# Attention layer: where the shared key's rotation, the second key/value phase and the last output chunks stand in the order of work

### What is the reference?

```python
def mla_mixer(h, w_in, q_norm_g, w_qb, kv_norm_g, w_kvb, q_head_g, k_head_g, w_out):
    proj = h @ w_in                                           # (B, S, 384 + 256 + 64)
    c_q, c_kv, k_rope = jnp.split(proj, [MLA_Q_RANK, MLA_Q_RANK + MLA_KV_RANK], axis=-1)
    q = (rms_norm(c_q, q_norm_g) @ w_qb).reshape(B, S, H, MLA_QK_DIM)        # H = 8, 192
    kv = (rms_norm(c_kv, kv_norm_g) @ w_kvb).reshape(B, S, H, MLA_NOPE_DIM + MLA_V_DIM)
    k_nope, v = kv[..., :MLA_NOPE_DIM], kv[..., MLA_NOPE_DIM:]
    k = jnp.concatenate([k_nope, k_rope broadcast over the heads], axis=-1)
    q = rms_norm(q, q_head_g); k = rms_norm(k, k_head_g)      # per head
    # rotary embedding on the last 64 dimensions of q and k
    # per block of 128 queries: logits, mask by chunk of 64 frames, softmax, times v
    return o @ w_out
```

### What was edited?

Three things change place, and no arithmetic is added or dropped. In the projections, `k_rope` of the tile before moves from between block 3 and `q_norm` to between blocks 4 and 5; the sums of the next layer norm go to bank 7 instead of 6, and the last `k_rope` uses banks 6 and 0. In `kv`, the first query unit's stages begin at step 1 in both groups; the transpose and `push` left over from group 0 run in steps 1 and 2 of group 1; the queued output chunks are taken two a step from step 4, and their banks come from the ring of four (2, 3, 4, 0) that keys and values use. Two of the five buffers for squared keys, which share space with the attention output tiles, are claimed at step 3.

```diff
@@ -866,14 +866,14 @@
                     STT(ckvn[:, tt, k, :], psum[:, 3 + k, :], prm[:, P_KVN + k:P_KVN + k + 1], rstd2[:], ALU.mult, ALU.mult,
                         [pb[3 + k], prmb, rstd2b], [ckb[tt]])
 
-            def k_rope(tt):
+            def k_rope(tt, b0, b1):
                 ts = slice(tt * 512, (tt + 1) * 512)
-                pr, prb = bank(7)
+                pr, prb = bank(b0)
                 for b in range(4):
                     MM(pr[:, b:b + 1], sqkr[:, b * 128:(b + 1) * 128], blocks[:, 0:1], True, True, [sqkrb, onesb], [prb],
                        signal=(b == 3))
                 COPY(ssr[:, tt * 4:tt * 4 + 4], pr[:, 0:4], [prb], [ssrb])
-                pr, prb = bank(6)
+                pr, prb = bank(b1)
                 MM(pr, rotb[:], xg[:], True, True, [constb, xgb[0]], [prb])
                 TT(t12[:, 0, :], xg[:], mrope[:, 0, :], ALU.mult, [xgb[0], mropeb], [tb_[0]])
                 TT(t12[:, 1, :], pr, mrope[:, 1, :], ALU.mult, [prb, mropeb], [tb_[1]])
@@ -890,12 +890,13 @@
                 proj(tt, range(0, 3))
                 ACT(sq3[:, 0:3, :], psum[:, 0:3, :], AF.Square, [pb[0], pb[1], pb[2]], [sq3b])
                 proj(tt, [3])
-                if tt > 0:
-                    k_rope(tt - 1)
                 q_norm(tt)
                 if tt < 2:
-                    N.sums(2 + tt, 6)
-                proj(tt, [4, 5])
+                    N.sums(2 + tt, 7)
+                proj(tt, [4])
+                if tt > 0:
+                    k_rope(tt - 1, 7, 6)
+                proj(tt, [5])
                 if tt < 2:
                     N.scale(2 + tt)
                 ACT(sq3[:, 3:5, :], psum[:, 3:5, :], AF.Square, [pb[3], pb[4]], [sq3c])
@@ -904,7 +905,7 @@
                 if tt == 0:
                     N.sq(3, 0, 80.5); N.sq(3, 1, 84.5)
                 kv_norm(tt)
-            k_rope(3)
+            k_rope(3, 6, 0)
             xg = xg0; xgb[0] = ar.buf('m_xg', 14, 1)
             vb = [ar.buf('m_v%d' % i, 55 + i * 65 / 64, 65 / 64) for i in range(16)]
             qnb = [[ar.buf('m_qn%d_%d' % (i, a), 71.5 + 2 * i + a, 1) for a in range(2)] for i in range(3)]
@@ -1024,7 +1025,7 @@
 
             def kv(G):
                 pssk, psskb = bank(1)
-                sqkb = [ar.buf('m_sqk%d' % i, 99.5 + i, 1) for i in range(5)]
+                sqkb = [ar.buf('m_sqk%d' % i, 99.5 + i, 1) for i in range(3)]
                 begun = []
                 rot4 = Rot([2, 3, 4, 0])
 
@@ -1035,14 +1036,20 @@
                     return b
                 prev = []
                 for i in range(16):
-                    for _ in range(2):
+                    if i in (1, 2):
+                        while fins and (i == 2 or len(fins) > 1):
+                            fins.pop(0)[1](rotp)
+                    if i == 3:
+                        sqkb.extend(ar.buf('m_sqk%d' % j, 99.5 + j, 1) for j in (3, 4))
+                    for _ in range(2 if i > 3 else 0):
                         if todo:
-                            todo.pop(0)(roty)
-                    if i >= 1 and not begun and not todo:
+                            todo.pop(0)(rotp)
+                    if i >= 1 and not begun:
                         qchain(8 * G)
                         begun.append(1)
                     if begun:
-                        tick()
+                        if stages:
+                            stages.pop(0)()
                     hl, tt = i // 4, i % 4
                     h = 4 * G + hl
                     ts = slice(tt * 512, (tt + 1) * 512)
@@ -1178,9 +1185,6 @@
                         values(*last)
                     last = (n, hh, jb, k)
                 values(*last)
-                if G == 0:
-                    while fins:
-                        fins.pop(0)[1](None)
             rem = []
             for _, f in fins:
                 rem.append(f)
```

### What does the profiler show before the change?

How to read it: one execution, slowest core, us unless ns; L and a number is a source line. 1 busy time by engine, 2 the same in 40 slices (tenths; PEclk the granted TensorE clock), 3 DMA queues, 4 the chain that set the end, 5 groups by cost and what they waited for, 6 DMA issues and landing times.

```text
span 4059.6 us, 62339 instructions; the slowest of 8 cores (4042.5 to 4059.6 us)
## 1 busy us (share of the span) xinstructions
PE 3833.1 (94%) x20815; PEld 1921.6 (47%) x21200; DVE 2053.1 (51%) x3754; ACT 1593.1 (39%) x2494; POOL 676.9 (17%) x758
## 2 busy tenths in 40 slices
PE   6999999999988889999999999999999888899999
PEld 3455454444435454444454554544444454544444
DVE  3444437737354446727534445476473544467272
ACT  2432334313267564413223333443132666644030
POOL 1233221010011111110022233210000111200100
PEclk8999999999999999999999999999999999999999
DMA  6222123454332121565451221233433322324643
GB/s 157 38 57 57 27 41 49 75 89 69 65 73 64 32 68 22 98 131 110 98 130 27 51 67 24 44 65 62 89 66 66 72 53 48 74 36 75 129 72 85
DMA packets 102710, 279.43 MB, mean 69 GB/s; under 512 B 10752, under 2 KB 11904, under 8 KB 102400
## 3 DMA queue, kind: packets, MB, share of 16 engines
q0 software_dynamic: 57824, 184.84, 26.9%
q1 hardware_dynamic: 44576, 90.58, 7.3%
HBM read 426.64 MB, written 16.78 MB: 109 GB/s over the span
## 4 chain that ended last, share of the span: by engine, by line
PE 86%; issue 4%; ACT 3%; DVE 3%; DMA 2%; POOL 1%; SPq 0%; ACTq 0%; DVEq 0%; POOLq 0%; another core or an unknown queue 0%
PE psum L371 83%; PE psum L1133 2%; ACT m_P L374 1%; DMA ring<-wts 1%; DVE hT L380 1%; DMA xT<-xin 1%; POOL r_u L384 1%; ACT m_sqq L374 0%; SPq L243 0%; DVE m_ot L377 0%; DMA m_rsq<-rstd 0%; ACT rstd L374 0%; ACT n_sq L374 0%; DVE r_ab L377 0%; DVE m_rden L1141 0%
## 5 line engine op out<-in xcount | busy, mean ns | idle before, releaser
L371 PE MATMUL psum<-hT,ring 128*128 128x512 bf16 x7915 | 1784.5, 382 | 41.2 <-DMA ring<-wts 14.7
L371 PEld LDWEIGHTS psum<-hT,ring 128*128 128x128 bf16 x8064 | 790.4, 98 | 1000.2 <-issue 72.3
L377 DVE TENSOR_TENSOR xT<-xT,psum 128x512 f32<-128x512 f32 x512 | 351.0, 687 | 697.4 <-PE psum L371 678.1
L374 ACT ACTIVATE f_c<-psum,prm_s 128x512 f32<-128x512 f32 x352 | 273.3, 777 | 1034.8 <-PE psum L371 1024.2
L380 DVE SCALAR_TENSOR_TENSOR f_c<-psum,prm_s,f_c 128x511 f32<-128x511 f32 x704 | 527.1, 749 | 253.6 <-ACT f_c L374 204.0
L371 PE MATMUL psum<-f_uT,ring 128*128 128x512 bf16 x2766 | 607.4, 379 | 2.6
L243 POOL DMA_DIRECT2D ring<-wts x390 | 208.4, 540 | 2066.1 <-PE psum L371 1961.8
L374 ACT ACTIVATE m_P<-psum,m_rstdk 128x512 bf16<-128x512 f32 (+3 forms) x640 | 386.7, 625 | 151.2 <-PE psum L1133 142.5
L371 PEld LDWEIGHTS psum<-f_uT,ring 128*128 128x128 bf16 x2816 | 275.5, 98 | 332.3
L1133 PE MATMUL psum<-m_v,m_P 128*128 128x129 bf16 x2176 | 235.8, 221 | 19.5 <-DVE m_ot L377 18.2
L371 PE MATMUL psum<-r_u,ring 128*128 128x512 bf16 x976 | 242.9, 379 | 6.9 <-DVE xT L377 2.6
(11 more groups left out here) (108 smaller groups left out, 3022.6 us busy)
## 6 DMA issues: line engine op xcount, KB each, us to landing
ring<-wts POOLq DMA_DIRECT2D x250, 512.0 KB, 6.9
ring<-wts POOLq DMA_DIRECT2D x128, 352.0 KB, 4.7
m_rope<-mrope SPq DMA_DIRECT2D x40, 512.0 KB, 4.1
xT<-xin SPq DMA_DIRECT2D x32, 512.0 KB, 13.9
r_rt<-rrope SPq DMA_DIRECT2D x32, 512.0 KB, 3.9
m_rsq<-rstd SPq DMA_DIRECT2D x128, 128.0 KB, 2.3
xout<-xT SPq DMA_DIRECT2D x32, 512.0 KB, 7.6
ring<-wts POOLq DMA_DIRECT2D x4, 1024.0 KB, 9.0
```

The source lines that it names most:

```text
L371: return kb.op('pe', lambda e: e.matmul(out, lhsT, rhs, start=start, stop=stop), reads, writes, signal)
L374: return kb.op('act', lambda e: e.activation(out=out, in_=in_, func=func, **kw), reads, writes)
L377: return kb.op('dve', lambda e: e.tensor_tensor(out=out, in0=a, in1=b, op=op), reads, writes)
```

### How long did it take before?

| what | value |
|---|---|
| median of 3 runs | 4066.88 us (4060.42 to 4383.11) |
| profiled execution | 4061.21 us |
| its span on the slowest core | 4059.6 us |
| spans of the eight cores | 4042.5 to 4059.6 us |
| mean granted TensorE clock of that core | 0.988 |
| TensorE (PE) matmuls busy | 3833.1 us (94%) |
| VectorE (DVE) busy | 2053.1 us (51%) |
| ScalarE (ACT) busy | 1593.1 us (39%) |
| GpSimd (POOL) busy | 676.9 us (17%) |
| chain that ended last, by engine | PE 86%, issue 4%, ACT 3%, DVE 3%, DMA 2%, POOL 1% |

### What was predicted before the run?

The prediction took TensorE (PE), 86% of the chain of waits, as the bound, so its pauses count. Terms of 5 + 3 + 1.5 = 9.5 us a layer, 19 us over two layers, gave 4046 us; range 4034 to 4060 us.

### Did it help?

Run time stayed within half a per cent, down by 0.34%.

| | kernel before | changed kernel |
|---|---|---|
| median time, 9 runs each | 4066.88 us | 4049.74 us |
| fastest run | 4060.42 us | 4048.16 us |
| profiled execution, span of the slowest core | 4061.21, 4059.6 us | 4049.59, 4048.5 us |
| mean span of the eight cores, worked out | 4051.9 us | 4039.4 us |

The ratio is 0.9966, 95% interval 0.9954 to 0.9979: some 14 us faster, within 2%.

What follows compares the result with a forecast made beforehand.

Steps and rivals of the forecast that it cites:

- 9.5 us a layer: Forecast sum over both phases and the clock: 5 + 3 + 1.5 us a layer, 19 us over two layers.
- 3 us plus 1.5 us of clock a layer: Second key and value phase: shorter pauses, about 3 us; less clock loss after pauses over all such places, 1.5 us.
- The pause at the start: Second key and value phase: PE's 1.44 us wait for the last attention output, partly filled by two matmul pairs, leaving about 0.6.
- the 1.27 us pause at the end: Last steps of the second key and value phase: this pause should go, as earlier query stages leave VectorE and ScalarE less.
- its strongest risk: Output chunks on the key and value banks make PE wait, 2 us a step; later rotation, 1 us a tile; 4070 us.
- forecast 5 us a layer: Projections: pauses before the query norm's and next norm's sums go, less about 1.3 us taken back.
- the two of 0.89 us: Projections: pauses of the next norm's sums, which shared bank 6 with the query norm, 0.89 us twice a layer, should go.
- the 1.3 us that was allowed for them: Projections: about 1.3 us taken back, as VectorE's work stays and next tiles' scaling precedes the key and value norm.

### Why was the prediction right, and which step of it missed?

The forecast was 4046 us, 20.9 us below the median of before. Measured were 4049.74 us, ratio 0.9966 (interval 0.9954 to 0.9979), which is some 14 us, and the time lies in the forecast range of 4034 to 4060 us. The mechanism held: TensorE sets the end, and what shortens its pauses shortens the kernel. The sum did not hold as well: 9.5 us a layer were added up, 19 us in all, and the stages gained 5.0 and 6.0 us. That the forecast time still came within 4 us owes something to luck, as the 19 us were taken off a value between the profiled 4061.21 us and the median of 4066.88 us.

**The main cause of the gain is the second key and value phase**: its query stages begin at step 1 and not at step 4. With the changed phase alone and the projections of before, the kernel ran at a ratio of 0.998 (interval 0.9968 to 0.9992), and the phase with the start of the attention behind it took 3.6 and 4.3 us less in the two layers. With only the stages early and the output chunks first as before, one run took 4048.0 us, and these two stages took 43.4 and 41.8 us, against 46.1 and 46.4 us before and 42.3 and 42.1 us with the whole change (each the sum of two medians over the cores). So the early stages bring most of it, and the later output chunks at most a little.

**Second phase, forecast 3 us plus 1.5 us of clock a layer: near in sum (3.8 and 4.3 us), different in kind.** The pause at the start fell from 1.44 to 0.58 us as forecast. But the 1.27 us pause at the end was that of the slowest core: VectorE had waited 1.12 us there for the copied query scale to land. Two other cores had 0.54 and 0.47 us at that place and five had nothing. What nearly all cores share is the clock, and the forecast's 1.5 us for it was too small. In the start of the attention nine matmuls took 3.65 us before and 2.11 us after on one core, and that stage alone fell by 1.76 and 1.71 us. To this comes the start of the phase: before, it ran at a granted clock of 0.76 over 7 us on 4 of 8 cores in the first sequence and on all 8 in the second. In the first, the cores that kept 1.00 took 30.9 to 31.4 us for the phase and the others 32.5 to 33.8 us. The crowding that the forecast named as its strongest risk came as two new pauses, 0.94 us for a bank that an output chunk's addition held, and 0.66 us for an operand that VectorE scaled behind two such additions; the 2 us a step that this risk would have needed did not come.

**Projections, forecast 5 us a layer: the stage itself nearly kept it (4.23 and 4.50 us), in part by two misses that cancel.** The three pauses in front of the query norm's sums (1.41, 1.41, 1.65 us) and the two of 0.89 us went away as forecast. Of new pauses 1.93, 0.42 and 0.43 us came, twice the 1.3 us that was allowed for them. The pause before the last rotation, which the forecast did not count, fell to 0.61 us, from 1.47 us in the first sequence and 1.75 us in the second.

**The step that missed: the forecast ended its count at the last tile.** The first key and value phase behind the projections, for which it had no term, grew by 3.05 and 2.80 us, so the moved rotation is worth 1.2 and 1.7 us a layer and not 5. With the moved rotation alone the ratio was 0.9987 (interval 0.9975 to 1.0). The largest part of the loss is a load. The rotary table has a single buffer, and the load for the last tile is issued after the rotation before it; the change brought these two rotations together, and VectorE waited 2.38 us for the table (nothing before), with the first key copies queued behind it. With the table in two buffers, and all else as changed, the phase took 23.93 and 23.83 us for 26.16 and 26.17, and the kernel took 4043.9 and 4046.0 us. With the last rotation on its old banks the wait for the table remained and the phase took 26.47 and 26.57 us, so the bank is not it. The remaining 0.8 and 0.5 us are VectorE's own work, which before was partly done earlier: with two buffers it had no wait over 0.2 us there, and PE still waited for it.

The clock is not a second reason for this loss. Before, in the first sequence, five cores kept 1.00 at the start of this phase and took 23.1 us for it; three were at 0.76 over 7 us and took 23.5 to 23.6 us. In the slow stretch PE's pauses over 0.1 us added up to 2.1 us and not 3.2 us, so a low clock cost only some 0.4 us there. In the changed kernel the five cores that kept 1.00 took 25.5 to 26.4 us.

The two levels are plain in the rows: in the start of the second group's attention, matmuls of 512 columns begin 0.43 us apart on the slowest core before (1.2 GHz) and 0.21 to 0.22 us apart after (2.4 GHz). The Trainium skill, "TensorE: Matmul & The Clock Gate", Part 1, says that a gate passes half of the clock's pulses to the array when it has been idle, and all of them when it has been busy. This case's traces agree in the two levels; what stood before the falls in the second phase and behind it was one pause of 1.44 us, or two of 0.76 to 1.05 us with work between them.

### What carries over to other kernels?

When an operation is moved later, look at what is tied to its end: a load into a single buffer that it frees moves with it, and the next reader may not have moved. The Trainium skill, "DMA: Bandwidth & Descriptors", Rules for kernel authors, says to issue a DMA early and wait on it late; here the second buffer that allows it took 2.2 to 2.3 us a layer off the phase. And follow the count into the stage behind the one that is changed, and check on a second core whether a pause of the slowest core is one of all cores.

### What did the runs show of the hardware that was not expected?

A low clock over several microseconds stood behind pauses of about one microsecond, and where these pauses were removed or shortened it was gone. In the two kernels that keep the second phase of before (the kernel before, and the one with the moved rotation alone), two pauses of 0.76 to 1.05 us stand about 1 us apart at the end of the phase. Behind them the start of the attention was at a granted clock of 0.86 over 12 us in 31 of 32 traced stretches (eight cores, two sequences, two kernels). On core 1 this cost 1.5 us in nine matmuls. In the first sequence one group of 18 weight loads took 4.9 to 5.3 us on seven cores, and 3.6 us on the eighth; that core, 3, had the same two pauses (0.77 and 0.77 us) and kept its clock. In the five kernels with the early query stages, none of 80 stretches was slow. Their pauses there were 0.45 and 0.67 us on the changed kernel's slowest core in the first sequence. With only the query stages early, the last pause was 0.77 us again on the slowest core, and again no core was slow; so it is not the last pause alone that decides, and what does is left open.

The start of the second phase shows the same. Behind the pause of 1.44 us the first 7 us were at 0.76 in 31 of 48 traced stretches, in three kernels; behind 0.58 us in none of 64, in four. The pause makes the low clock possible and not certain, so a trace of one core does not tell what it costs.
